# Turning attention probabilities by products with diagonals of the reciprocal sums

## What was changed

`probs` no longer scales the exponentials. It writes, for every map, a diagonal matrix of the reciprocal sums (for c's second maps multiplied by the factor that holds the negated lambda) into a buffer that earlier held products of the index. `turned` computes the transposed, scaled block as a product of the exponentials with that diagonal; for c two products accumulate in PSUM, one for each map. The buffer holds eight diagonals, all of it for one tile of c, half of it for one tile of the others, so VectorE waits until TensorE has read the earlier ones.

```diff
+    def weights_of(t, maps):
+
+        lo = 0 if maps == 8 else 512 * t
+        return shaped(dots.rearrange("p a b -> p (a b)")[:, lo:lo + maps * P], maps, P)
+
...
             for kt in range(t + 1):
                 b = psum.claim(pe, f"{name}_pt{t}{kt}")
                 for e in range(4):
-                    m = e if maps == 4 else 4 * (e // 2) + e % 2
-                    last = transpose(b[:, e * P:(e + 1) * P], scores_of(Ls[i % 2], t, maps)[:, m, kt * P:(kt + 1) * P])
+                    parts = [e] if maps == 4 else [4 * (e // 2) + e % 2, 4 * (e // 2) + e % 2 + 2]
+                    for m in parts:
+                        last = mm(b[:, e * P:(e + 1) * P], scores_of(Ls[i % 2], t, maps)[:, m, kt * P:(kt + 1) * P],
+                                  weights_of(t, maps)[:, m, :], m == parts[0], m == parts[-1])
                 last.then_inc(psum.full_of(f"{name}_pt{t}{kt}"), 1)
...
         def probs(i, t):
             name, maps, _, _ = ATTENDED[i]
-            n = P * (t + 1)
-            L = scores_of(Ls[i % 2], t, maps)
...
             V.reciprocal(rec, den)
             dve.drain()
-            V.tensor_tensor(L, L, rec.unsqueeze(2).broadcast_to([P, maps, n]), ALU.mult)
             if name == "c":
+                V.tensor_scalar(shaped(rec, 2, 4)[:, :, 2:4], shaped(rec, 2, 4)[:, :, 2:4], lam[:, 68:69], None, ALU.mult)
+                if t:
+                    dve.wait_ge(*psum.filled("c_pt00"))
                 dve.drain()
-                for g in range(2):
-                    V.scalar_tensor_tensor(L[:, 4 * g:4 * g + 2, :], L[:, 4 * g + 2:4 * g + 4, :], lam[:, 68:69],
-                                           L[:, 4 * g:4 * g + 2, :], ALU.mult, ALU.add)
+            else:
+                before = ATTENDED[i - 1][0]
+                dve.wait_ge(*psum.filled("c_pt11" if before == "c" else f"{before}_pt{t}{t}"))
+            V.tensor_tensor(weights_of(t, maps), kit.ident.unsqueeze(1).broadcast_to([P, maps, P]),
+                            rec.unsqueeze(2).broadcast_to([P, maps, P]), ALU.mult)
             dve.drain().then_inc(S["probs"], 1)
```

## The computation

```python
# differential_attention (c); four heads, two maps each
logits = jnp.einsum('bthmd,bshmd->bmhts', qb, k).astype(jnp.float32) * scale
logits = jnp.where(causal[None, None], logits, NEG_INF)
probs = jax.nn.softmax(logits, axis=-1)
diff = probs[:, 0] - lam * probs[:, 1]
return jnp.einsum('bhts,bshd->bthd', diff.astype(v.dtype), v)

# forgetting_attention (b); a and d differ in mask, d has a sink in the sum
probs = jax.nn.softmax(logits, axis=-1).astype(v.dtype)
return jnp.einsum('bhts,bshd->bthd', probs, v)
```

## Baseline

| quantity | before |
|---|---|
| time, median of 3 runs | 1681.28 us (1680.44 to 1684.38) |
| time of the profiled execution | 1682.12 us |
| its span | 1680.3 us |
| TensorE busy (PE) | 1594.1 us (95%) |
| VectorE busy (DVE) | 1093.7 us (65%) |
| ScalarE busy (ACT) | 767.5 us (46%) |
| share of the chain that ended last: PE, DVE, ACT | 83%, 10%, 2% |
| mean granted TensorE clock | 0.977 |

### Profiler output for the unedited kernel

The page is one execution under the profiler, slowest core; times in us unless marked ns, Lnnn a source line. Parts: engine busy times, 40 slices in busy tenths (PEclk is TensorE's granted clock), DMA queues, the critical chain, the costliest instruction groups (busy, mean ns, idle before and its releaser), DMA issues.

```text
span 1680.3 us, 29569 instructions
## 1 busy us (share of the span) xinstructions
PE 1594.1 (95%) x12124; PEld 1425.4 (85%) x12124; DVE 1093.7 (65%) x1609; ACT 767.5 (46%) x1151; POOL 0.2 (0%) x4
## 2 busy tenths in 40 slices
PE   7999989999999989899999989999999979999998
PEld 7987569998898856799989877899889978799887
DVE  2865666776466666577854897666353798766545
ACT  3524254444345332544443355655344446655434
POOL 0000000000000000000000000000000000000000
PEclk9999899999999989899999999999999989999999
DMA  7421024655642200366554432456554433355552
GB/s 249 145 87 52 1 80 138 193 175 201 198 138 69 77 26 1 125 216 199 190 201 121 122 80 92 159 176 201 190 197 134 127 92 109 103 189 198 186 190 100
DMA packets 186310, 232.23 MB, mean 138 GB/s; under 512 B 22560, under 2 KB 161600, under 8 KB 186048
## 3 DMA queue, kind: packets, MB, share of 16 engines
q1 hardware_dynamic: 186176, 230.34, 42.5%
HBM read 229.28 MB, written 1.05 MB: 137 GB/s over the span
## 4 chain that ended last, share of the span: by engine, by line
PE 83%; DVE 10%; DVEq 3%; issue 2%; ACT 2%; DMA 1%; ACTq 0%; SPq 0%
PE banks L432 82%; DVE all_ring_rounded L2757 2%; DVE all_rest L2926 1%; DVE all_work L2861 1%; DMA all_ring<-in_w_ple_gate 1%; DVEq L2860 1%; DVE x_state L381 0%; DVE all_work L2823 0%; PE banks L2240 0%; DVEq L384 0%; DVE all_work L2819 0%; DVE all_work L2845 0%; ACT all_rest L2579 0%; DVEq L2821 0%; PE banks L927 0%
## 5 line engine op out<-in xcount | busy, mean ns | idle before, releaser
L432 PE MATMUL banks<-all_mix_rounded,all_ring_rounded 128*128 128x256 f32 (+2 forms) x3584 | 666.7, 287 | 17.0 <-DVEq L428 7.5
L432 PEld LDWEIGHTS banks<-all_mix_rounded,all_ring_rounded 128*128 128x128 f32 (+2 forms) x3584 | 566.5, 193 | 26.6 <-DVEq L428 8.7
L432 PE MATMUL banks<-all_work_rounded,all_ring_rounded 128*128 128x256 f32 x1792 | 511.1, 285 | 0.0
L432 PE MATMUL banks<-all_ring_rounded,all_work_rounded 128*128 128x512 f32 (+1 forms) x1856 | 462.4, 377 | 3.2 <-DVE all_ring_rounded L2757 1.7
L432 PEld LDWEIGHTS banks<-all_ring_rounded,all_work_rounded 128*128 128x128 f32 x1856 | 347.0, 188 | 69.6 <-issue 2.7
L432 PEld LDWEIGHTS banks<-all_work_rounded,all_ring_rounded 128*128 128x128 f32 x1792 | 346.1, 193 | 1.8 <-issue 1.4
L2757 DVE TENSOR_TENSOR all_ring_rounded<-all_ring,all_ring_rounded 128x2048 fp32r<-128x2048 f32 x104 | 237.6, 2291 | 149.6 <-ACT all_ring_rounded L2575 146.8
L1609 DVE TENSOR_TENSOR all_ring_rounded<-all_ring,all_ring_rounded 128x2048 fp32r<-128x2048 f32 (+2 forms) x96 | 213.6, 2232 | 83.3 <-ACT all_ring_rounded L1366 80.8
L2575 ACT ACTIVATE all_ring_rounded<-all_ring 128x2048 fp32r<-128x2048 f32 x104 | 198.2, 1910 | 118.9 <-DMA all_ring<-in_w_mlp_down 87.1
L1366 ACT ACTIVATE all_ring_rounded<-all_ring 128x2048 fp32r<-128x2048 f32 (+2 forms) x96 | 177.7, 1858 | 112.4 <-DMA all_ring<-in_w_in 54.3
L432 PE MATMUL banks<-all_work 64*64 64x64 f32 (+10 forms) x2084 | 172.9, 272 | 18.5 <-ACTq L1541 6.0
(11 more groups left out here) (258 smaller groups left out, 1252.8 us busy)
## 6 DMA issues: line engine op xcount, KB each, us to landing
all_ring<-in_w_in SPq DMA_DIRECT2D x48, 1024.0 KB, 5.4
all_ring<-in_w_mlp_up SPq DMA_DIRECT2D x32, 1024.0 KB, 5.4
all_ring<-in_w_mlp_down SPq DMA_DIRECT2D x32, 1024.0 KB, 4.9
all_ring<-in_ffn_w_gate SPq DMA_DIRECT2D x22, 1024.0 KB, 5.3
all_ring<-in_ffn_w_up SPq DMA_DIRECT2D x22, 1024.0 KB, 5.5
all_ring<-in_ffn_w_down SPq DMA_DIRECT2D x22, 1024.0 KB, 4.9
all_ring<-in_w_out SPq DMA_DIRECT2D x16, 512.0 KB, 4.3
all_ring<-in_w_out SPq DMA_DIRECT2D x8, 1024.0 KB, 5.0
```

Of the source, the lines that this page charges most:

```text
L432: ins = self.nc.tensor.matmul(out, lhsT, rhs, start=start, stop=stop)
```

## Measured

Slower: a run takes 0.78% more time than it did.

The changed kernel is slower: 1695.26 us (median of four runs, 1693.38 to 1696.09) beside 1680.86 us for the kernel before on the same chip. The ratio is 1.0078, with a 95% interval of 1.0063 to 1.0092, or some 13 us; the medians themselves are 14.4 us apart.

What follows compares the result with a forecast made beforehand. TensorE was taken to bound the kernel (busy 95%): its added 7.5 us a layer, less 1.2 us in a gap and 0.7 us overlapped, less VectorE's 1.2 us, gave about 4.5 us, 9 us in both: 1690 us, range 1685 to 1694 us.

Steps and rivals of the forecast that it cites:

- TensorE sets the end, and a product costs more than a transposition: Attention stretches of both second-kind layers: TensorE mostly awaited; four products take 0.81 us, eight transpositions 0.87 us.
- c pays twice: Turning of c: two products added per block, so a filled bank goes from 0.44 us to about 1.7 us.
- The new wait of VectorE is hidden: c's second tile: VectorE's wait for the first tile's products should be hidden, as VectorE was ahead there.
- The sum, 4.5 us a layer and 9 us in all: Both second-kind layers: 5.6 us left of TensorE's 7.5 us, less VectorE's 1.2 us, about 4.5 us a layer.
- The term for d: Turning of d: products cost TensorE 1.2 us more over the three banks of a mixer.
- c's first tile: First of c's three banks: 0.44 us becomes about 1.7 us; c's three banks together cost 3.9 us more.
- VectorE's 0.67 us ahead of it: Ahead of c's first tile: a short scaling replaces the combining step, saving about 0.7 us that TensorE waited for.
- The price of a bank: TensorE's turning: a filled bank goes from 0.44 us to about 0.85 us for a, b, d, 1.7 us for c.
- ScalarE's copying: Turning of c and b: about 0.7 us of TensorE's added time overlaps the copying of their earlier banks.
- VectorE's shorter work for a's second tile: a's second tile: VectorE's work shrinks from 1.23 us to about 0.69 us, on the chain of waits.
- the 1.2 us of a's products: Turning of a: TensorE's added 1.2 us falls into a gap in which it waits for VectorE.
- The strongest way to the other side: Both layers: products fit gaps, VectorE's some 4.6 us a layer counts, 1672 us; faster by over 0.3% had chance 0.05.

## Looking back

### Why the prediction was right in direction and too low in size

The main cause of the measured outcome is the price of the products on TensorE, the engine that everything waits for in these stretches. The changed kernel took 1695.26 us where the kernel before took 1680.86 us; with transpositions put back on TensorE, which leaves the scaling out of the result, and everything else of the change left in, it took 1678.96 us, beside 1681.0 us for the kernel before. In what follows, a, b, c and d are the four kinds of attention; a tile is 128 rows of queries, and each block of 128 by 128 probabilities is turned into a quarter of a bank: one bank for a first tile, two for a second.

- **TensorE sets the end, and a product costs more than a transposition: right.** A transposition leaves one matmul record, a product of 32-bit numbers two: b's twelve blocks left 12 records before and 24 after. There TensorE went on to its next work after 1.46 us with transpositions and after 2.87 us with products: 0.12 and 0.24 us a block. With the kernel before and nothing but the transpositions of the probabilities made into products with the identity, the time rose by 0.54% (0.37 to 0.71%).
- **c pays twice: right.** It adds two products for each block. With the second product left out the kernel was 0.44% above the kernel before instead of 0.78%.
- **The new wait of VectorE is hidden: right.** Before it writes the diagonals of c's second tile, VectorE waits until TensorE has read those of the first. It stood there for 3.34 us in the first layer, but with a separate buffer and no such wait the kernel took 1694.30 us, as with it.
- **The sum, 4.5 us a layer and 9 us in all: too small.** 1690 us was forecast, with 1685 to 1694 us as the range, and the median lies 1.3 us above its end. The two layers lost 6.27 and 5.73 us in the profiled executions. (The forecast put the second one near 1450 us; in the kernel before it runs from 1372.71 to 1450.59 us, which changes nothing in the sum.) The term for d was right: 1.2 us forecast, 1.29 us measured. Three terms were mis-sized:
  - c's first tile. The forecast took 0.44 us for its four transpositions and 1.7 us for the eight products in their place, the pace of a busy TensorE. The transpositions had taken 0.58 us in the first layer and 0.90 us in the second, at granted clocks of 0.84 and 0.50, after TensorE had been idle for 4.5 us. The products took 3.57 and 2.54 us, at granted clocks of 0.50 and 0.73, after it had been idle for 3.8 us. Some of this came back: in the first layer the thirty small products right behind took 5.51 us at 0.57, where they had taken 6.26 us at 0.50. Up to c's second tile 2.07 and 1.54 us were left. Less VectorE's 0.67 us ahead of it, which was forecast as 0.7 us, the loss at this place was 1.40 and 0.87 us, not about 0.6 us. How much of it is the clock stays open, as no run changes the clock alone.
  - The price of a bank. 0.85 us was forecast for four products, from products with a diagonal elsewhere in the kernel, against 0.44 us for four transpositions; b's three banks took 0.96 us each, against 0.49 us. TensorE's turning grew by 1.41 us at b and 2.75 us at c's second tile, where 1.2 and 2.6 us were forecast, and about 0.55 us of it hid behind ScalarE's copying, where 0.7 us was forecast. The loss at the two places was 3.6 us a layer (1.14 and 2.47 us), not 3.1 us.
  - VectorE's shorter work for a's second tile, counted as 0.5 us gained. Nothing was gained: the stretch from b's values to the output projection took 19.17 us before and 19.13 us after. The forecast hid the 1.2 us of a's products in a wait of TensorE's for VectorE, and took VectorE's 0.5 us off as a gain besides. The only such wait at a was 0.71 us long in the kernel before, and TensorE's longer turning of a, 0.77 us more up to a's values, filled it. The saving is real where TensorE isn't slowed: with the transpositions put back, TensorE's wait for VectorE at that place was 0.2 us instead of 0.7 us, and the kernel ended 0.14% below the kernel before.
- **The strongest way to the other side, that the products fit into gaps and VectorE's whole saving counts, 1672 us: did not happen.** VectorE's busy time did fall by 8.8 us, but with TensorE's part undone the whole of the rest brought only about 2 us.

The waits of TensorE that carry the point on a (total, times, longest) are, in the kernel before,

```profile
PE banks L432 <- DVEq L2778: 0.7, 1, 0.7
```

and in the kernel with the transpositions put back,

```profile
PE banks L432 <- DVEq L2783: 0.2, 1, 0.2
```

In the trace of the kernel before, the 104 transposition records that read `all_work`, 96 of them of probabilities, have a median of 273 ns. The Trainium skill, "TensorE: Matmul & The Clock Gate", Part 4, says that a transposition is a matmul in a transpose mode with the identity as an operand, and gives about 275 ns for one of bf16 data inside a kernel. The trace agrees, for 32-bit data. The same page of the Trainium skill, under Terms, calls that mode four times faster for FP32. By the pace of b's blocks here a transposition is 2.0 times as fast as a product, and the measurement decides.

### What to carry to other kernels

Scaling on the way through a product looks free when a transposition is due anyway, but a transposition of 32-bit data was the cheaper instruction here, 0.12 us a block against 0.24 us: count the records of either form in a trace of the same kernel first, and see which engine the stretch waits for. Work moved from an engine with slack to the one that sets the end is paid for nearly in full; of the 8.8 us that VectorE saved, about 2 us were on the path. Where one engine waits for another, the length of that wait bounds what can be hidden in it and gained from it together: it was 0.71 us at a, and TensorE's own longer work took all of it.

### What the runs showed of the hardware that was not expected

The products of c's first tile ran at about half pace. The rows of the changed kernel by stretch give its bounds and length, the busy time of TensorE, its weight loads, VectorE, ScalarE and GpSimd (with instructions), then the granted clock and what the DMA did:

```profile
980.30:983.90 3.60, 3.59 (x17) 3.59 (x18) 0.43 (x2) 0.00 (x0) 0.00 (x0) 0.50 0.02 5
...
997.25:1001.80 4.55, 3.83 (x34) 3.64 (x32) 4.20 (x7) 1.19 (x2) 0.00 (x0) 1.00 0.00 2
1379.93:1382.50 2.57, 2.57 (x17) 2.57 (x18) 0.43 (x2) 0.00 (x0) 0.00 (x0) 0.73 0.01 3
```

A granted clock of 0.50 is the lower of TensorE's two levels, 1.2 GHz. TensorE had stood idle for 3.82 us before. The lower level itself is not the change's doing. In the kernel before, TensorE was idle for 4.50 us at that place; the four transpositions still ran mostly at the upper level, and the thirty products behind them ran at the lower one (in the second layer the transpositions did so too, at 0.50):

```profile
982.00:982.70 0.70, 0.64 (x5) 0.64 (x6) 0.53 (x2) 0.00 (x0) 0.00 (x0) 0.82 0.00 0
982.70:988.90 6.20, 6.20 (x32) 6.20 (x31) 5.92 (x6) 0.60 (x1) 0.00 (x0) 0.50 0.01 3
```

The records of the changed kernel's two tiles, one instruction group each (count, durations as minimum, median, maximum, first and last start), carry it: 421 ns for one at the lower level in c's first tile, against 275 ns at the full clock in its second.

```profile
L432 PE MATMUL banks<-all_rest,all_work x16: 421/421/579, 980.3 to 983.7; 128*128 128x128 f32 x16
```

```profile
L432 PE MATMUL banks<-all_rest,all_work x32: 275/275/377, 997.2 to 1000.8; 128*128 128x128 f32 x32
```

By pace, sixteen records took 3.57 us there and thirty-two 3.84 us here. So in this kernel, work put right behind a wait of TensorE's was dearer than the same work in the middle of a busy stretch. A part of that came back in the first layer, where the thirty products behind it took 5.51 us instead of 6.26 us.
